# First gathers issued ahead of most expert weights; constants in two lots; one buffer for each tile of y

## The edit

The four tiles of the first gathers are issued ahead of the loads of all experts but 0 to 3 and 5 to 7. The 27 lots of the experts 4 and 8 to 15 are issued one or two for each tile of the expert stage, and w_pg, p and w_pp a few tiles later than before. In the mixer the constants come under three semaphores: those for b_out at the start, three at slot 4, three at slot 8; w_out comes in two halves at slots 5 and 6. In the last stage each of the 16 tiles of y has a buffer, the loads stand ahead of the stores, GpSimd issues the first four stores, and the two scratch tiles of the sums become one.

```diff
--- before.py
+++ after.py
@@ -345,6 +345,7 @@
             for part in (0, 32):
                 eng.dma_start(out=brow_f[part:part + 1, :], in_=rows[:, R_BOUT:R_BOUT + 1024]).then_inc(sm("b_const_in"), 16)
                 eng.dma_start(out=brow_f2[part:part + 1, :], in_=rows[:, R_LNIB:R_LNIB + 1024]).then_inc(sm("b_const_in"), 16)
+            eng.dma_start(out=tri_f[:], in_=tri).then_inc(sm("b_const_in"), 16)
             for k in range(NSLOTS):
                 tt, sl = divmod(k, 8)
                 if tt < 3 and sl == 0:
@@ -360,13 +361,14 @@
                         eng.dma_start(out=G[:, 4 * sl + r_, :], in_=gl[sl][32 * r_:32 * r_ + 32, :, :]).then_inc(
                             sm("G_in%d" % sl), 16)
                 if k == 4:
-                    eng.dma_start(out=bc_ag[:], in_=rows[:, R_LNIG:R_LNIG + 1024].partition_broadcast(128)).then_inc(sm("b_const_in"), 16)
-                    eng.dma_start(out=bc_g1[:], in_=rows[:, R_L1G:R_L1G + 1024].partition_broadcast(128)).then_inc(sm("b_const_in"), 16)
-                    eng.dma_start(out=bc_b1[:], in_=rows[:, R_L1B:R_L1B + 1024].partition_broadcast(128)).then_inc(sm("b_const_in"), 16)
-                    eng.dma_start(out=wr_sb[:], in_=w_r_v).then_inc(sm("b_const_in"), 16)
-                    eng.dma_start(out=br_sb[:], in_=b_r.partition_broadcast(128)).then_inc(sm("b_const_in"), 16)
-                    eng.dma_start(out=tri_f[:], in_=tri).then_inc(sm("b_const_in"), 16)
-                    eng.dma_start(out=cst_sb[:], in_=cst).then_inc(sm("b_const_in"), 16)
+                    eng.dma_start(out=bc_ag[:], in_=rows[:, R_LNIG:R_LNIG + 1024].partition_broadcast(128)).then_inc(sm("ag_in"), 16)
+                    eng.dma_start(out=cst_sb[:], in_=cst).then_inc(sm("l1_const_in"), 16)
+                    eng.dma_start(out=wr_sb[:], in_=w_r_v).then_inc(sm("l1_const_in"), 16)
+                if k == 8:
+                    eng.dma_start(out=bc_g1[:], in_=rows[:, R_L1G:R_L1G + 1024].partition_broadcast(128)).then_inc(sm("l1_const_in"), 16)
+                    eng.dma_start(out=bc_b1[:], in_=rows[:, R_L1B:R_L1B + 1024].partition_broadcast(128)).then_inc(sm("l1_const_in"), 16)
+                    eng.dma_start(out=br_sb[:], in_=b_r.partition_broadcast(128)).then_inc(sm("l1_const_in"), 16)
+                if k == 4:
                     eng.wait_ge(sm("zrow_done"), 1)
                     eng.dma_start(out=xh_dram[NT:NT + NSLOT, :], in_=zrow[:]).then_inc(sm("zrow_out"), 16)
                 for g in tiles_at(k + 3, at_out):
@@ -780,8 +782,8 @@
                         own.step(i_)
                         own.sync()
                         eng.sem_inc(sm("c_mv"), 4)
-                if k == 6:
-                    eng.wait_ge(sm("b_const_in"), 176)
+                if k == 3:
+                    eng.wait_ge(sm("b_const_in"), 80)
                     for part in (0, 32):
                         seq(eng.scalar_tensor_tensor(brow_f[part:part + 1, :], brow_f2[part:part + 1, :], ALPHA,
                                                      brow_f[part:part + 1, :], ALU.mult, ALU.add))
@@ -789,6 +791,8 @@
                     eng.tensor_tensor(brow_hl[32:33, :], brow_f[32:33, :], brow_hl[32:33, :], ALU.subtract).then_inc(
                         sm("brow_done"), 1)
                     eng.tensor_copy(tri_b[:], tri_f[:]).then_inc(sm("tri_done"), 1)
+                if k == 7:
+                    eng.wait_ge(sm("ag_in"), 16)
                     seq(eng.tensor_scalar(bc_ag[:], bc_ag[:], ALPHA, None, ALU.mult, ALU.bypass))
                 for g in tiles_at(k + 1, at_out):
                     eng.wait_ge(sm("res_in%d" % (g % NRES)), 16 * (g // NRES + 1))
@@ -814,6 +818,8 @@
                         eng.wait_ge(sm("std1_done"), g + 1)
                         seq(eng.reciprocal(rs1[:, g:g + 1], rs1[:, g:g + 1]))
                     eng.wait_ge(sm("mv1_done"), g + 1)
+                    if g == 0:
+                        eng.wait_ge(sm("l1_const_in"), 80)
                     seq(eng.scalar_tensor_tensor(r_[:], r_[:], mv1[:, g, 0:1], bc_g1[:], ALU.subtract, ALU.mult))
@@ -947,8 +953,10 @@
             for k in range(NSLOTS):
                 if k + 2 < 32:
                     load_slab(k + 2)
-                if k == 4:
-                    eng.dma_start(out=wob[:], in_=w_out_v).then_inc(sm("wob_in"), 16)
+                if k in (5, 6):
+                    hw = slice(4 * (k - 5), 4 * (k - 5) + 4)
+                    eng.dma_start(out=wob[:, hw, :], in_=w_out_v[:, hw, :]).then_inc(sm("wob_in"), 16)
+                if k == 6:
                     eng.dma_start(out=brow_b[:], in_=rows[:, R_BPG:R_BPG + 1024]).then_inc(sm("brow_in"), 16)
                 if 24 <= k < 30:
                     if k == 24:
-                if k == 38:
-                    full("o", 15, 1)
-                    eng.wait_ge(sm("x1_done"), 16)
-                    full("xt", 15, 1)
-                    eng.wait_ge(sm("xhb_done"), 16)
-                    for r_ in range(NRES):
-                        eng.wait_ge(sm("x1_out%d" % r_), 16 * (4 if r_ == 0 else 3))
-                    for e_ in (4, 8):
-                        for part in range(3):
-                            load_expert(eng, e_, part)
-                    eng.dma_start(out=wob[:], in_=w_pg_v).then_inc(sm("w_pg_in"), 16)
-                if k == 39:
-                    full("lg", 15)
-                    for e_ in (9, 10, 11):
-                        for part in range(3):
-                            load_expert(eng, e_, part)
...
@@ -1335,6 +1327,17 @@
                                        out_offset=bass.IndirectOffsetOnAxis(ap=idx[:, 24 + g:25 + g], axis=0),
                                        in_=ybo[:, :], in_offset=None, bounds_check=NT - 1, oob_is_err=False).then_inc(sm("yo_out"), 16)
 
+            def weights(i):
+
+                lots = [2, 2] + [2, 1] * 4 + [1, 2, 2, 2, 2, 2, 2]
+                first = sum(lots[:i])
+                for n in range(first, min(first + (lots[i] if i < 17 else 0), 27)):
+                    e_ = (4, 8, 9, 10, 11, 12, 13, 14, 15)[n // 3]
+                    if e_ == 12 and n % 3 == 0:
+                        eng.wait_ge(sm("down_done"), 12)
+                        eng.wait_ge(sm("ov_pe"), OV_PE)
+                    load_expert(eng, e_, n % 3)
+
             eng.wait_ge(sm("zrow_out"), 16)
             for r_ in range(2):
                 eng.wait_ge(sm("xh_out%d" % r_), 16 * 8)
@@ -1342,26 +1345,26 @@
             eng.wait_ge(sm("idx_done"), 1)
             for i in range(4):
                 gather(i)
-            gather_over(0)
             eng.memset(ybo[:], 0.0).then_inc(sm("ybo_zero"), 1)
+            for r_ in range(NRES):
+                eng.wait_ge(sm("x1_out%d" % r_), 16 * (4 if r_ == 0 else 3))
             eng.wait_ge(sm("ybo_zero"), 1)
             for i in range(24):
                 g, c = divmod(i, 6)
-                if i == 8:
-                    eng.wait_ge(sm("down_done"), 12)
-                    eng.wait_ge(sm("ov_pe"), OV_PE)
-                for n in range(2 * (i - 8), 2 * (i - 8) + 2) if 8 <= i < 14 else ():
-                    load_expert(eng, 12 + n // 3, n % 3)
-                if i == 14:
+                if i + 4 < 24:
+                    gather(i + 4)
+                weights(i)
+                if i == 17:
+                    eng.dma_start(out=wob[:], in_=w_pg_v).then_inc(sm("w_pg_in"), 16)
+                if i == 18:
                     eng.wait_ge(sm("down_done"), 24)
                     eng.wait_ge(sm("ov_pe"), OV_PE * 2)
                     eng.dma_start(out=p16[:], in_=ps.rearrange("(g p) f -> p g f", p=128)).then_inc(sm("p16_in"), 16)
-                if i == 15:
+                if i == 19:
                     eng.dma_start(out=wpp[:], in_=w_pp_v).then_inc(sm("wpp_in"), 16)
-                if i + 4 < 24:
-                    gather(i + 4)
-                if c == 1 and g >= 1:
-                    scatter_over(g - 1)
+                if c == 1:
+                    if g >= 1:
+                        scatter_over(g - 1)
                     gather_over(g)
                 if i >= 1:
@@ -1412,16 +1415,16 @@
         NPP = 12
         pp_ = Area(nc, 129024, 178176)
         ppv = [pp_("ppv%d" % i, [128, 1024], F32) for i in range(NPP)]
-        NYR = 14
         yin = Area(nc, 12288, 61440)
         yr = [yin("yr%d" % i, [128, 1024], F32) for i in range(12)]
         late = Area(nc, 178176, SBUF_SIZE)
-        yr += [late("yr%d" % i, [128, 1024], F32) for i in range(12, NYR)]
+        yr += [late("yr%d" % i, [128, 1024], F32) for i in range(12, 15)]
+        yr.append(Area(nc, hot_at, hot_at + 4096)("yr15", [128, 1024], F32))
         N3 = 3
         rb = [late("rb%d" % i, [128, 1024], BF16) for i in range(N3)]
         rT = [late("rT%d" % i, [128, 8, 128], BF16) for i in range(N3)]
         gt = [late("gt%d" % i, [128, 1024], F32) for i in range(2)]
-        sq = [late("sq%d" % i, [128, 1024], BF16) for i in range(2)]
```

(55 more changed lines are left out.)

## The program it belongs to

```python
x = layer_norm(x, ln_in_g, ln_in_b)                       # (2, 8192, 1024) float32
h = x @ w_in + b_in                                       # 1024 -> 2560 columns
a_val, a_gate, b_gate, c_gate, v = split(h)
a = silu(layer_norm(causal_depthwise_conv(a_val * sigmoid(a_gate), w31), conf_ln_g, conf_ln_b))
s = b_gate * causal_depthwise_conv(c_gate * v, w3)
x = layer_norm(ALPHA * x + concat([a, s]) @ w_out + b_out, ln1_g, ln1_b)
g_p, g_idx = top_k(softmax(x @ w_rg + b_rg), 1)           # one of 4 groups
e_p, e_idx = top_k(softmax(logits of that group's 4 experts), 2)
combine = g_p * e_p / sum(e_p)                            # spread over 16 experts
y = sum over experts of (silu(x @ w_gate) * (x @ w_up) * combine) @ w_down   # 1024 -> 256 -> 1024
r = ALPHA * x + y
x = layer_norm(r + sigmoid(r @ w_pg + b_pg) * (p @ w_pp), ln2_g, ln2_b)
```

## Where the time went without the edit

| | before |
|---|---|
| timed runs, us | 850.32, 866.34, 898.28 (median 866.34) |
| profiled execution, us | 845.76 |
| its span, slowest core (core 4), us | 844.2 |
| span of the other cores, us | 827.4 to 835.7 |
| TensorE busy, us (share) | 616.9 (73%) |
| VectorE busy, us (share) | 487.5 (58%) |
| ScalarE busy, us (share) | 291.6 (35%) |
| GpSimd's DMA queue, MB and share of 16 DMA engines | 67.65, 47.4% |
| SyncE's DMA queue, MB and share | 56.57, 21.0% |
| chain that ended last: TensorE, DMA, VectorE, issue | 44%, 20%, 19%, 11% |

### Profiler output for the unedited kernel

One profiled execution on the slowest core, in us unless ns is written; L12 is line 12 of the kernel. 1 busy time (PEld: TensorE's weight loads), 2 busy tenths in 40 slices (PEclk: granted clock), 3 DMA queues, 4 the chain that ended last, 5 costly groups with the idle time before them and its releaser, 6 DMA issues.

```text
span 844.2 us, 12924 instructions; the slowest of 8 cores (827.4 to 844.2 us)
## 1 busy us (share of the span) xinstructions
PE 616.9 (73%) x3778; PEld 339.8 (40%) x3836; DVE 487.5 (58%) x1084; ACT 291.6 (35%) x454; POOL 124.8 (15%) x152
## 2 busy tenths in 40 slices
PE   0785589969976899879762029879768896798850
PEld 0453334745454654546562015435324443343320
DVE  4867638884778745788765003223211335667998
ACT  0411331245022431214220004324412534699982
POOL 2311000000000011102031102314522310000000
PEclk9988789989998899899755559999978998899995
DMA  7799969678835589679989982307999313833424
GB/s 171 159 180 172 183 159 132 126 163 208 113 57 121 136 172 169 133 163 219 198 171 176 167 175 81 107 14 137 216 252 243 118 44 122 319 105 104 172 101 174
DMA packets 78441, 129.38 MB, mean 153 GB/s; under 512 B 16374, under 2 KB 51702, under 8 KB 78234
## 3 DMA queue, kind: packets, MB, share of 16 engines
q0 software_dynamic: 49888, 67.65, 47.4%
q1 hardware_dynamic: 26170, 56.57, 21.0%
q10 hardware_dynamic: 2304, 4.20, 1.4%
HBM read 148.45 MB, written 35.91 MB: 218 GB/s over the span
## 4 chain that ended last, share of the span: by engine, by line
PE 44%; DMA 20%; DVE 19%; issue 11%; ACT 4%; DVEq 1%; SPq 1%; ACTq 0%; POOLq 0%
PE pb L427 11%; DMA xg<-xh_spill,idx 9%; PE pb L1041 8%; DMA wslab<-w_in 5%; PE pb L1065 4%; PE pb L460 3%; PE pb L462 2%; PE pb L486 2%; PE pb L1525 2%; DVE yr L1625 2%; DMA resb<-xs 2%; PE pb L1486 2%; DMA y_spill<-yb,idx 1%; DMA x1r<-x_spill 1%; DVE tc L659 1%
## 5 line engine op out<-in xcount | busy, mean ns | idle before, releaser
L427 PE MATMUL pb<-xnT,wslab 128*128 128x512 bf16 x617 | 158.1, 411 | 34.7 <-DMA wslab<-w_in 17.3
L427 PEld LDWEIGHTS pb<-xnT,wslab 128*128 128x128 bf16 x640 | 64.6, 104 | 118.4 <-issue 61.6
L1259 DVE SCALAR_TENSOR_TENSOR hid<-sg,wts,pb 128x256 bf16<-128x256 f32 x48 | 23.1, 480 | 144.6 <-ACT sg L1192 120.8
L1041 PE MATMUL pb<-wgu,xT 128*128 128x512 bf16 x376 | 95.6, 396 | 5.9 <-ACT xT L1175 1.6
L934 POOL DMA_DIRECT2D wslab<-w_in x32 | 35.1, 1098 | 290.0 <-PE pb L427 188.4
L1525 PE MATMUL pb<-wob,rT 128*128 128x512 bf16 x249 | 63.4, 398 | 0.7 <-issue 0.4
L1041 PEld LDWEIGHTS pb<-wgu,xT 128*128 128x128 bf16 x384 | 38.5, 102 | 53.4 <-issue 14.6
L1029 PE MATMUL pb<-idb,xg 128*128 128x128 bf16 x192 | 16.3, 234 | 53.8 <-DMA xg<-xh_spill,idx 53.8
L1175 ACT COPY xT<-pb 128x1024 bf16<-128x1024 bf16 x24 | 24.3, 1012 | 73.5 <-PE pb L1029 72.5
L1065 PE MATMUL pb<-wd,hT 128*128 128x512 bf16 x182 | 48.5, 392 | 1.1 <-DVE yb L1249 0.6
L569 ACT ACTIVATE sv<-pb,pps 128x512 f32<-128x512 f32 x16 | 11.0, 688 | 101.5 <-PE pb L427 101.5
(11 more groups left out here) (252 smaller groups left out, 1115.1 us busy)
## 6 DMA issues: line engine op xcount, KB each, us to landing
wgu<-w_gu POOLq DMA_DIRECT2D x32, 512.0 KB, 22.0
wslab<-w_in POOLq DMA_DIRECT2D x16, 768.0 KB, 9.3
wslab<-w_in POOLq DMA_DIRECT2D x16, 512.0 KB, 8.1
xt<-xs SPq DMA_DIRECT2D x16, 512.0 KB, 6.4
wd<-w_down POOLq DMA_DIRECT2D x16, 512.0 KB, 29.3
x1r<-x_spill SPq DMA_DIRECT2D x16, 512.0 KB, 8.2
yr<-y_spill SPq DMA_DIRECT2D x16, 512.0 KB, 5.8
out<-yr SPq DMA_DIRECT2D x16, 512.0 KB, 2.7
```

The source lines that it names most:

```text
L427: i_ = eng.matmul(b[:, :], ws[:, dc, c * 128:(c + 1) * 128], xnT[tt % 2][:, dc, :], start=dc == 0, stop=dc == 7)
L1041: i_ = eng.matmul(banks[1 + u % 2][:, :], xT[(u // 2) % 2][:, dc, :], wslot[e_ % 12][0][:, dc, :], start=dc == 0, stop=dc == 7)
```

## A guess before measuring

A DMA paces most of the four stages; gains of 34 + 33 - 10 + 6 + 6 = 69 us come off the lowest earlier time, 850.32 us, giving 781. Adding 5 for the spread makes 786 us, range 762 to 815.

## Timing with the edit

Change in run time: -5.1%.

| | before | after |
|---|---|---|
| timed runs, us | median 859.92 (850.32 to 898.28) | median 809.4 (806.64 to 848.5) |
| ratio of after to before | | 0.949 (95% interval 0.9428 to 0.9552) |
| profiled execution, us | 845.76 | 806.64 |
| span of core 4, us | 844.2 | 803.8 |
| mean over 8 cores: first gather issued, us | 465.1 | 456.9 |

A forecast was written before the change was run, and what follows sets the result against it.

The forecast's parts named there:

- First gather: Entry to the experts: a gather behind weights, 38.73 us in the chain, would cost about 5 us, taking off 34 us.
- Second stall: Expert stage: a gather, 35.72 us in the chain beside experts 12 to 15's lots, would cost nothing; 33 us off.
- Ten us for tiles paced by the queue: Expert stage: 95 us of weight lots barely fit 99 us of idle DMA time, so 10 us of gain is lost.
- The strongest way to a slower kernel: Expert stage: scatters behind lots, three y buffers, hold tiles; 95 us replaces 74 us stalls, about 887 us; slower: chance 0.02.
- Start: Kernel start, DMA 0.98 busy: 1 MB of constants moves past it at 184 GB/s, gaining about 6 us.
- End: Last stage: loads no longer stand behind stores, which held a load for 6.82 us of the chain; gain 6 us.

## Afterwards

### Why the prediction was right in direction and wrong in size

The prediction was 786 us: 850.32, the lowest time known, less a gain of 69 us, and 5 us added for the spread. The time was 809.4 us, inside the range of 762 to 815, but the gain was 43 us (5.1%) and not 69. On 866.34 us, the median of the three times known then, the ratio 0.949 gives 822 us, outside the range.

**The main cause of the outcome.** The kernel became faster because the first gather of the expert stage no longer stands in GpSimd's DMA queue behind 19 lots' worth of weights (a lot is a load of 512 KB; they were those of experts 4 and 8 to 11 and w_pg): on core 4 TensorE's wait for it fell from 40.63 to 5.31 us. With the expert stage of the change alone the kernel took 817.2 us (ratio 0.9612), 33 of the 43 us. The other 10 us are the constants and w_out at the start, whose shares were not tried apart: on the mean over the cores the first gather is issued at 467.2 us without that part and at 456.9 us with it. The gain stayed at 43 us because the lots pile up at tiles 9 to 17 of the stage, twelve lots and w_pg within nine tiles, and the tiles' scatters and gathers wait behind them. With the same bytes spaced evenly, w_pg three tiles later, and experts 4 and 8 loaded in the idle time ahead of the gathers, the kernel took 791.4 us; with those two experts early but the late lots as dense as in the change, 804.05 us; with the twelve late lots left out, 790.59 us.

**First gather, 34 us: right.** The prediction let the first gather cost 5 us in place of 38.73. Core 4 gained 35.3 us between its issue and the first transpose.

**Second stall, 33 us: the first step that failed.** Before, the chain of waits gave a gather 35.72 us at 600 us, while the lots of experts 12 to 15 were loading. The prediction let gathers cost nothing after the first and took nearly all of the piece as removable. But the gathers are issued four tiles ahead. While this one was under way TensorE worked on the earlier tiles, 44.02 of the 60 us from 580 to 640 us, and it waited for gathers 2.27, 6.02 and 4.89 us. The kernel after without the twelve lots of experts 12 to 15 shows what there was to take: from the first transpose to the last stage 182.6 us on core 4, against 202.4 before. That is 20 us and not 33, and 11 us on the mean over the cores (177.1 against 187.9): four of the eight cores ran their overflow branch within the stall and had nothing to gain (183.0 to 187.0 us before, 184.7 to 185.9 without the lots). About 6 of the 20 us were no wait but slower matmuls: TensorE was busy 165.8 us at a granted clock of 0.92 before and 159.9 us at 0.97 without the lots.

**Ten us for tiles paced by the queue: the second step that failed.** The prediction set 95 us of weights against 99 us of idle DMA time, said that they barely fit, and took off 10 us. The sum was about right, as the evenly spaced run shows (791.4 us with every byte). The places were not. Idle time counts only where lots are issued. On core 4 the DMA was busy at a share of 0.12 from 440 to 460 us, when little was queued, at 0.45 from 520 to 540 us, when GpSimd had stood 20.89 us at a gather with the lots behind it, and at 0.61 from 620 to 660 us, when the last lots had long been issued. From 540 to 620 us it was at 1.02 and 1.03, and TensorE lost 18.8 of the last 40 us. The charge on core 4 is the expert stage after, 208.3 us, less the 186.3 us without the twelve lots, 22 us in place of 10; on the mean over the cores it is 197.6 - 180.7 = 17 us. It ate what the second stall had to give: from the first transpose to the last stage core 4 took 202.4 us before and 204.7 after, and the mean over the cores 187.9 and 194.1.

**The strongest way to a slower kernel**, as the prediction had it, was that each tile's scatter, with three buffers of y, is held by the lots ahead of it in the queue. That happened: two scatters are 26.75 and 26.93 us of the chain of core 4 after. Its price of 95 us was far too high, since most lots pass beside the work. And three buffers are at most a small part of it: with four, the time was 801.08 us, the expert stage 2.2 us shorter on the mean over the cores, and the waits, 27.80 and 28.11 us, were on gathers.

**Start, 6 us for 1 MB of constants moved past the first slabs of w_in: about right.** Core 4 issued its first gather 6.7 us earlier; the mean over the cores is 8.2 us. Here too a long piece of the chain, 33.51 us of waiting for a slab of w_in, went away for a gain of under 10 us.

**End, 6 us for loads of x1 that no longer stand behind stores: wrong, it was nothing.** The x1 loads of 6.82 us and less did leave the chain. With the new expert stage and the old last stage, that last stage took 145.03 us on core 4 with loads of 6.25 and 5.53 us in its chain, and the new last stage took 146.28 us. VectorE works 112 us in either. So the pieces in the chain stood for no time that could be gained; that the work in flight hid them fits this, but was not tried by itself.

What is left open: how much of the gain of the evenly spaced kernel belongs to w_pg at tile 20 in place of 17 and how much to the lots was not tried apart. The low granted clock of cores 2 and 3 in one profiled last stage is not explained; it was not seen in the profiled runs of the experiments.

### What to carry to other kernels

A prefetched transfer's length in the chain of waits is not what its removal gives: take the idle time of the busy engine around it (16 us of 60 here), not the piece (35.72 us), and add what a lower granted clock costs it meanwhile (6 us here). When loads are moved off a critical gather, draw up the DMA's load tile by tile, with the first and the last tile at which each load may go, and even it out; a sum of bytes against a sum of idle time hides the dense stretch. Idle time just ahead of the critical gather is worth filling with as much as can drain before it (with six lots there the DMA was 1.04 busy and the first gather still took only 4.17 us of the chain on core 4), and no more: with 19 lots' worth there it took 38.73 us.

### What was not expected of the hardware

The DMA at a share of 1.0 moved very different rates: 172 GB/s before, ahead of the experts, with little but converting weight loads in the queue, 225 to 233 GB/s from 540 to 620 us after, with lots, gathers and scatters mixed, and 253 and 265 GB/s from 560 to 580 and from 580 to 600 us of the evenly spaced kernel. A busy share of 1.0 therefore doesn't tell the rate. The Trainium skill ("DMA: Bandwidth & Descriptors", "Bandwidth") has 341 GB/s for a load of 1 MB from GpSimd on a lone core; no run here has a core alone, and for the converting lots with all cores at work the measured 172 GB/s decides.

A full DMA did not by itself cost TensorE much: from 580 to 620 us of core 4, at a DMA share of 1.06, it worked 36.61 of 40 us in the evenly spaced kernel, and at 1.03 21.22 of 40 in the kernel after. The scatters' pieces in the chain were 13.39 and 19.28 us in the first and 26.75 and 26.93 in the second; that it is the depth of the backlog that decides fits these numbers, but it was not measured by itself.
